# Up products of the latent attention in three rounded passes, with the queries' rotary turn as columns of their weights

**Trace summary.** One profiled execution on the slowest core, in us unless ns is written; L12 is line 12 of the kernel. 1 busy time (PEld: TensorE's weight loads), 2 busy tenths in 40 slices (PEclk: granted clock), 3 DMA queues, 4 the chain that ended last, 5 costly groups with the idle time before them and its releaser, 6 DMA issues.

```text
span 1469.4 us, 22957 instructions
## 1 busy us (share of the span) xinstructions
PE 1424.5 (97%) x9653; PEld 990.3 (67%) x9659; DVE 668.9 (46%) x1057; ACT 467.1 (32%) x774; POOL 27.5 (2%) x37
## 2 busy tenths in 40 slices
PE   6999999999999999999999999999999999999998
PEld 3975754544445444444434459999999778988886
DVE  5787631100111001101001029888888676777775
ACT  3534321111111111111111134433354254454544
POOL 0011000000000000000000000000020000000000
PEclk9999999999999999999999999999999999999999
DMA  9949999999999999999999997888768730455651
GB/s 371 376 174 410 427 415 406 416 426 431 428 427 432 428 423 432 428 426 432 428 426 431 427 390 241 311 307 308 248 215 285 265 115 25 163 172 179 203 189 57
DMA packets 110502, 481.07 MB, mean 327 GB/s; under 512 B 3896, under 2 KB 51257, under 8 KB 89713
## 3 DMA queue, kind: packets, MB, share of 16 engines
q1 hardware_dynamic: 108896, 476.72, 82.0%
q0 software_dynamic: 736, 2.31, 0.4%
q10 hardware_dynamic: 817, 1.25, 0.2%
HBM read 479.21 MB, written 1.06 MB: 327 GB/s over the span
## 4 chain that ended last, share of the span: by engine, by line
PE 76%; DMA 15%; DVE 5%; ACT 2%; issue 1%; SPq 0%; ACTq 0%; DVEq 0%
PE psum L1774 17%; DMA arena<-in_w_up_dram 13%; PE psum L1796 8%; PE psum L2029 7%; PE psum L1898 5%; PE psum L1893 5%; PE psum L1913 4%; PE psum L1960 4%; PE psum L1747 3%; PE psum L1729 3%; PE psum L1448 3%; PE psum L1906 3%; PE psum L1888 2%; DMA arena<-in_w_in_dram 2%; PE psum L1637 2%
## 5 line engine op out<-in xcount | busy, mean ns | idle before, releaser
L1774 PE MATMUL psum<-arena,mixT 128*64 128x384 f32 x2016 | 333.9, 489 | 17.5 <-DMA arena<-in_w_up_dram 9.7
L1774 PEld LDWEIGHTS psum<-arena,mixT 128*64 128x64 f32 x2016 | 144.3, 137 | 208.7 <-issue 184.0
L2628 DVE TENSOR_TENSOR mixT<-small,psum 128x384 f32<-128x384 f32 x32 | 26.4, 826 | 491.3 <-PE psum L1774 491.3
L1796 PE MATMUL psum<-arena,small 128*64 128x512 f32 x768 | 171.9, 596 | 0.0
L1796 PEld LDWEIGHTS psum<-arena,small 128*64 128x64 f32 x768 | 52.3, 137 | 96.2 <-issue 94.4
L2703 DVE TENSOR_TENSOR ff_w_lo<-arena,ffn_w_hi 128x2048 fp32r<-128x2048 f32 x43 | 98.2, 2284 | 0.0
L1898 PE MATMUL psum<-ff_x_parts,ff_w_lo 128*128 128x256 f32 x704 | 91.8, 283 | 0.6 <-DVE ff_w_lo L2703 0.6
L1898 PEld LDWEIGHTS psum<-ff_x_parts,ff_w_lo 128*128 128x128 f32 x704 | 88.7, 191 | 3.0 <-DVE ff_w_lo L2703 1.2
L1094 ACT ACTIVATE small<-psum 128x384 f32<-128x384 f32 x32 | 15.8, 493 | 211.3 <-PE psum L1782 211.3
L1124 ACT ACTIVATE ffn_w_hi<-arena 128x2048 fp32r<-128x2048 f32 x43 | 81.9, 1906 | 0.0
L1893 PE MATMUL psum<-ff_x_parts,ffn_w_hi 128*128 128x512 f32 x336 | 80.3, 391 | 0.0
(11 more groups left out here) (417 smaller groups left out, 1982.8 us busy)
## 6 DMA issues: line engine op xcount, KB each, us to landing
arena<-in_w_gate_dram SPq DMA_DIRECT2D x31, 3072.0 KB, 29.9
arena<-in_w_up_dram SPq DMA_DIRECT2D x31, 3072.0 KB, 32.1
arena<-in_w_down_dram SPq DMA_DIRECT2D x31, 3072.0 KB, 28.1
arena<-in_ffn_w_in_dram SPq DMA_DIRECT2D x43, 1024.0 KB, 7.6
arena<-in_w_ada_dram SPq DMA_DIRECT2D x18, 2048.0 KB, 12.5
arena<-in_w_mod_dram SPq DMA_DIRECT2D x11, 2048.0 KB, 13.8
arena<-in_w_in_dram SPq DMA_DIRECT2D x11, 2048.0 KB, 11.4
arena<-in_ffn_w_out_dram SPq DMA_DIRECT2D x22, 1024.0 KB, 5.0
```

Of the source, the lines that this page charges most:

```text
L1774: last = pe.matmul(b[64 * half:64 * half + 64, 0:HALF_E], lhsT=xeT[:, k, u * SLOTS:(u + 1) * SLOTS], rhs=w[:, k, half * HALF_E:(half + 1) ...
L1796: last = pe.matmul(bank[6][64 * half:64 * half + 64, :], lhsT=hiddenT[:, f % 3, 64 * (f // 3):64 * (f // 3) + 64], rhs=down[:, f, half * 5 ...
```

**Old kernel.**

| | us |
|---|---|
| three runs, median (lowest to highest) | 1471.24 (1471.12 to 1472.61) |
| the profiled execution | 1471.19 |
| its span, first to last instruction | 1469.4 |
| TensorE busy | 1424.5 |
| VectorE busy | 668.9 |
| ScalarE busy | 467.1 |

**Computes.**

```python
cq = rmsnorm(q_lat, q_norm)                       # 256 tokens x 256
q = (cq @ w_uq).reshape(B, S, MLA_HEADS, MLA_NOPE + MLA_ROPE)      # 8 heads of 64 + 32
q_nope, q_pe = q[..., :MLA_NOPE], q[..., MLA_NOPE:]
ckv = rmsnorm(kv_lat, kv_norm)                    # 256 tokens x 128
kv = (ckv @ w_ukv).reshape(B, S, MLA_HEADS, MLA_NOPE + MLA_V)
k_nope, v = kv[..., :MLA_NOPE], kv[..., MLA_NOPE:]
...
q_pe = rope(q_pe, cos[:, :, None, :], sin[:, :, None, :])
k_pe = rope(k_pe_raw, cos, sin)

def rope(x, cos, sin):
    half = x.shape[-1] // 2
    x1, x2 = x[..., :half], x[..., half:]
    return jnp.concatenate([x1 * cos - x2 * sin, x1 * sin + x2 * cos], axis=-1).astype(x.dtype)
```

**Change tried.** The up products are done in three rounded passes. ScalarE rounds the normed latents (`lat_hi`) and the up weights (`uq_hi`, `ukv_hi`), VectorE makes `lat_lo`, `uq_lo` and `ukv_lo`. The query weights are laid out as 128 columns per head in place of 96: the 32 more are the rotary columns in turned order, the first half with its sign changed, so the product gives the turned rows on partitions 96 to 127. The four jobs `pe_rot` go. VectorE multiplies these rows with the sine straight out of the job's bank into `turned_q`; for this the sine stands on partitions 96 to 127 too, which is one more activation early in the kernel. On ScalarE the rounding of the up weights stands ahead of the sigmoid of `z_ga3`. On VectorE the last eight `ada_steps` ahead of the query jobs become three there and five behind the copy of the keys, and the lo parts for `z_gb0_2` and `z_gb1_2` go behind the four query jobs. Semaphores are merged to make room: `mg_sums` and `mg_spread` become two counts of `mg_products`, and `lat_ready` the first count of `lat_parts` (hunks that do only this are left out below).

```diff
@@ -67,7 +67,7 @@
...
         + [f"mla_{qk}{i}" for i in range(4) for qk in "qk"] + ["mla_v0", "mla_v1", "z_gb0_2"]
-        + [f"pe_rot{i}" for i in range(4)] + ["kpe_rot", "z_gb1_2", "z_gb2_2", "col_ada", "z_gb3_2"]
+        + ["kpe_rot", "z_gb1_2", "z_gb2_2", "col_ada", "z_gb3_2"]
         + [f"branch_{ab}{i}" for ab in "ab" for i in range(4)] + [f"out2_{i}" for i in range(4)])
@@ -244,6 +244,12 @@
...
         mid_w_hi = [rounded(f"mid_w_hi{q}", RING * SLOT_W + q * 1024, 2048 if q % 2 == 0 else 1024) for q in range(4)]
+        uq_hi, uq_lo = rounded("uq_hi", 0, 2048, hT_at), rounded("uq_lo", 0, 2048, mixT_at)
+        MLA_SLOT = PLACE[("mid", "mla_up")][0]
+        ukv_hi = rounded("ukv_hi", MLA_SLOT * SLOT_W + 2560, 1024)
+        ukv_lo = rounded("ukv_lo", MLA_SLOT * SLOT_W + 1536, 1024)
+        lat_hi = rounded("lat_hi", (RING + 1) * SLOT_W + 3072, 3 * T).rearrange("p (c t) -> p c t", c=3)
+        lat_lo = rounded("lat_lo", 0, 3 * T, small_at).rearrange("p (c t) -> p c t", c=3)
         merged_parts = rounded("merged_parts", 4 * SLOT_W, 2 * KD * T).rearrange("p (k s t) -> p k s t", k=KD, s=2)
@@ -476,6 +482,15 @@
...
                                              lambda h, b: ca_v[:, b, 64 * h:64 * h + 64], ca_bias, 4))}
+
+        uq_raw, ukv_raw = ring(MLA_SLOT)[:, 0:1536], ring(MLA_SLOT)[:, 1536:2560]
+
+        def by_head(w, width):
+
+            return w.rearrange("p (a n) -> p a n", n=width)
+
+        turned_q = [small[:, 768 + 512 * i:1280 + 512 * i].rearrange("p (a t) -> p a t", a=2)[64:96, :, :] for i in range(2)] \
+            + [squares[64:96, 4 + 2 * i:6 + 2 * i, :] for i in range(2)]
 
@@ -909,6 +924,7 @@
...
             act.wait_ge(sem("angles_ready"), 1)
+            nc.scalar.activation(rope_cs[96:128, 0, :], angle[64:96, 2, :], ACT.Sin)
             nc.scalar.activation(rope_cs[64:96, :, :], angle[64:96, 2:4, :], ACT.Sin).then_inc(sem("rope_ready"), 1)
@@ -1223,10 +1239,19 @@
...
                 take_by_act(f"z_cav{i}", ca_v[:, :, 256 * i:256 * i + 256], ACT.Copy)
+            act.wait_ge(sem("lat_parts"), 1)
+            nc.scalar.activation(lat_hi, latT, ACT.Copy).then_inc(sem("mla_hi"), 1)
             warm(ACT.Sigmoid)
...
                     round_w(f"z_ga{i + 2}")
+                if i == 3:
+                    act.wait_ge(sem("mla_up_full"), 32)
+                    nc.scalar.activation(by_head(uq_hi, 128)[:, :, 0:96], by_head(uq_raw, 96), ACT.Copy).then_inc(sem("mla_hi"), 1)
+                    nc.scalar.activation(by_head(uq_hi, 128)[:, :, 96:112], by_head(uq_raw, 96)[:, :, 80:96], ACT.Copy, scale=-1.0)
+                    nc.scalar.activation(by_head(uq_hi, 128)[:, :, 112:128], by_head(uq_raw, 96)[:, :, 64:80], ACT.Copy)\
+                      .then_inc(sem("mla_hi"), 1)
+                    nc.scalar.activation(ukv_hi, ukv_raw, ACT.Copy).then_inc(sem("mla_hi"), 1)
                 take_by_act(f"z_ga{i}", gate_aT[:, 2 * i:2 * i + 2, :], ACT.Sigmoid)
@@ -2104,24 +2129,35 @@
...
 
-            pe.wait_ge(sem("mla_up_full"), 32)
-            pe.wait_ge(sem("lat_ready"), 1)
-            both = ring(PLACE[("mid", "mla_up")][0])
-            uq = both[:, 0:1536].rearrange("p (k n) -> p k n", k=2)
-            ukv = both[:, 1536:2560].rearrange("p (k h n) -> p k h n", k=1, h=8)
+            def mla_job(name, hi, lo, cols, at, chunks):
+
+                b = open_job(name)
+                n_k = len(chunks)
+                parts = [(w.rearrange("p (k n) -> p k n", k=n_k), x) for w, x in ((hi, lat_hi), (hi, lat_lo), (lo, lat_hi))]
+                for n, (w, x) in enumerate(parts):
+                    if n == 2:
+                        pe.wait_ge(sem("lat_parts"), at)
+                    for c, (first, width) in enumerate(cols):
+                        for k in range(n_k):
+                            last = pe.matmul(b[0:width, c * T:(c + 1) * T], lhsT=w[:, k, first:first + width], rhs=x[:, chunks[k], :],
+                                             start=n == 0 and c == 0 and k == 0, stop=n == 2 and k == n_k - 1, skip_group_check=True)
+                close_job(last)
+
+            pe.wait_ge(sem("mla_hi"), 3)
+            pe.wait_ge(sem("lat_parts"), 2)
             for i in range(4):
-                linear_job(f"mla_q{i}", uq, [(192 * i, 96), (192 * i + 96, 96)], latT)
-                linear_job(f"mla_k{i}", both[:, 1536:2560].rearrange("p (k n) -> p k n", k=1),
-                           [(256 * i, 64), (256 * i + P, 64)], latT[:, 2:3, :])
+                mla_job(f"mla_q{i}", uq_hi, uq_lo, [(256 * i, P), (256 * i + P, P)], 4, (0, 1))
+                if i == 0:
+                    pe.wait_ge(sem("mla_hi"), 4)
+                mla_job(f"mla_k{i}", ukv_hi, ukv_lo, [(256 * i, 64), (256 * i + P, 64)], 5, (2,))
+            v_hi, v_lo = (w.rearrange("p (h c) -> p h c", h=8)[:, :, 64:128] for w in (ukv_hi, ukv_lo))
             for tb in range(2):
                 b = open_job(f"mla_v{tb}")
-                close_job(product(b[:, :], [latT[:, 2, tb * P:(tb + 1) * P]], [ukv[:, 0, :, 64:128]]))
+                for n, (x, w) in enumerate(((lat_hi, v_hi), (lat_lo, v_hi), (lat_hi, v_lo))):
+                    last = pe.matmul(b[:, :], lhsT=x[:, 2, tb * P:(tb + 1) * P], rhs=w, start=n == 0, stop=n == 2, skip_group_check=True)
+                close_job(last)
             z_job("z_gb0_2")
-            pe.wait_ge(sem("job_emptied"), EMPTIED_DVE["mla_q3"])
-            for i in range(4):
-                b = open_job(f"pe_rot{i}")
-                close_job(pe.matmul(b[0:96, :], lhsT=K("rot_half")[0:96, 0:96], rhs=mla_q[0:96, 2 * i:2 * i + 2, :],
-                                    start=True, stop=True))
+            pe.wait_ge(sem("job_emptied"), EMPTIED_DVE["z_kv"])
             b = open_job("kpe_rot")
@@ -2871,7 +2907,7 @@
...
                                                    in1=rstd[:, (c // 2) * T:(c // 2 + 1) * T], op0=ALU.mult, op1=ALU.mult)
-            i.then_inc(sem("lat_ready"), 1)
+            i.then_inc(sem("lat_parts"), 1)
             rest_w("z_cav1")
@@ -2879,26 +2915,35 @@
...
             rest_w("z_ga2")
+            dve.wait_ge(sem("mla_hi"), 1)
+            nc.vector.tensor_tensor(lat_lo, latT, lat_hi, ALU.subtract).then_inc(sem("lat_parts"), 1)
             ada_steps(3)
             rest_w("z_ga3")
-            ada_steps(8)
-
+            ada_steps(3)
+            dve.wait_ge(sem("mla_hi"), 2)
+            nc.vector.tensor_tensor(by_head(uq_lo, 128)[:, :, 0:96], by_head(uq_raw, 96), by_head(uq_hi, 128)[:, :, 0:96], ALU.subtract)\
+              .then_inc(sem("lat_parts"), 1)
+            dve.wait_ge(sem("mla_hi"), 3)
+            nc.vector.scalar_tensor_tensor(out=by_head(uq_lo, 128)[:, :, 96:112], in0=by_head(uq_raw, 96)[:, :, 80:96], scalar=-1.0,
+                                           in1=by_head(uq_hi, 128)[:, :, 96:112], op0=ALU.mult, op1=ALU.subtract)
+            nc.vector.tensor_tensor(by_head(uq_lo, 128)[:, :, 112:128], by_head(uq_raw, 96)[:, :, 64:80],
+                                    by_head(uq_hi, 128)[:, :, 112:128], ALU.subtract).then_inc(sem("lat_parts"), 1)
+            dve.wait_ge(sem("mla_hi"), 4)
+            nc.vector.tensor_tensor(ukv_lo, ukv_raw, ukv_hi, ALU.subtract).then_inc(sem("lat_parts"), 1)
+
+            dve.wait_ge(sem("rope_ready"), 1)
+            cos, sin = tables(rope_cs[64:96, 1, :], rope_cs[96:128, 0, :], 2)
             for i in range(4):
                 take_job(f"mla_q{i}")
-                empty_job(nc.vector.tensor_scalar(mla_q[0:96, 2 * i:2 * i + 2, :], job_wide(f"mla_q{i}")[0:96, :, :], ROPE_SCALE_2, None,
-                                                  ALU.mult))
-                if i in (1, 2):
-                    rest_w(f"z_gb{i - 1}_2")
-
-            dve.wait_ge(sem("rope_ready"), 1)
-            pe3 = pe_tmp.rearrange("p (a t) -> p a t", a=2)[64:96, :, :]
-            cos, sin = tables(rope_cs[64:96, 1, :], rope_cs[64:96, 0, :], 2)
+                nc.vector.tensor_scalar(mla_q[0:96, 2 * i:2 * i + 2, :], job_wide(f"mla_q{i}")[0:96, :, :], ROPE_SCALE_2, None, ALU.mult)
+                empty_job(nc.vector.scalar_tensor_tensor(out=turned_q[i], in0=job_wide(f"mla_q{i}")[96:128, :, :], scalar=ROPE_SCALE_2,
+                                                         in1=sin, op0=ALU.mult, op1=ALU.mult))
+            rest_w("z_gb0_2")
+            rest_w("z_gb1_2")
             for i in range(4):
-                take_job(f"pe_rot{i}")
                 q = mla_q[64:96, 2 * i:2 * i + 2, :]
-                empty_job(nc.vector.tensor_tensor(pe3, job_wide(f"pe_rot{i}")[64:96, :, :], sin, ALU.mult))
                 step(nc.vector.tensor_tensor(q, q, cos, ALU.mult))
-                step(nc.vector.tensor_tensor(q, q, pe3, ALU.add))
+                step(nc.vector.tensor_tensor(q, q, turned_q[i], ALU.add))
             b = take_job("kpe_rot")
@@ -2908,6 +2953,7 @@
...
               .then_inc(sem("mla_ready"), 1)
+            ada_steps(5)
             rest_w("z_gb3_2")
```

(8 more changed lines are left out.)

**Forecast.** The prediction took the chain into the second attention as the bound: TensorE to z_gb2_2's end, then branch_a0's rounding. With w_branch_a's late load starting that rounding 3.3 us later, 1471.2 + 3.3 = 1474.5 us, range 1472.2 to 1476.9.

**After the run.** The edit hardly moved the run time (+0.3%).

The changed kernel took 1476.4 us (median of seven executions, 1475.2 to 1479.8) against 1471.55 us of the kernel before, measured beside it (1470.9 to 1473.5): a ratio of 1.003 with a 95% interval of 1.0019 to 1.0042. It is slower, by 4.9 us, where 3.3 had been forecast. The profiled execution has a span of 1474.9 us against 1469.4.

A forecast was written before the change was run, and what follows sets the result against it.

The forecast's parts named there:

- The bound: Ahead of the second attention: w_branch_a's load, not TensorE, releases branch_a0's rounding, 3.3 us later; chance 0.72.
- TensorE's part: Up products and turn: TensorE relieved of 7.0 us, 1.8 lost on the way, z_gb2_2 done at 1177.3.
- the waits at the head: First up products: TensorE waits about 0.7 and 0.9 us for the rounded operands and remainders.
- the relief: TensorE up to the end of z_gb2_2: reached 5.2 us earlier than before.
- VectorE's sum: VectorE from mla_q3 at 1157.6 through the five moved steps: 20.2 us, so w_branch_a is issued at 1177.8.
- The landing: Load of w_branch_a, 2 MB: 8.1 us taken from issue to arrival, so it lands at 1185.9.
- the estimate was 6.8 us: Landing of w_branch_a by the skill page's formula: 6.8 us, sum +2.0 us, 1473.2; the prediction went by the rows.
- as the same, moved along: Clock between 1190 and 1200: the loss stays the same but shifts, with up to 1.5 us more as upper end.
- the chain follows whole: Behind branch_a0's rounding: ScalarE's work and VectorE's order stay the same, so the whole 3.3 us delay carries on.
- a result of 1476: Clock behind TensorE's longer gap: by the skill page's half-rate rule the sum could be 1476.

The follow-up runs named there:

- e2: The kernel before with only the last five ada17 steps moved behind the copy of the keys; 1484.53 us.
- e7: The changed kernel with the five late ada17 steps ahead of the turn of the keys instead of behind its copy; 1472.31 us.
- e4: The changed kernel with ada17's eight steps in VectorE's gaps: five early, two between query jobs, one behind the remainder for z_gb0_2; 1465.75 us.
- e5: e4 with 96 columns per head and the four turn products back, so the passes alone; 1469.83 us.
- e8: The changed kernel again, unaltered, on the second chip; 1479.89 us, ratio to before 1.0036 to 1.0069.
- e6: The changed kernel with SyncE holding the load of w_branch_b until z_gb3_2 is done; 1479.06 us.
- e3: The changed kernel with the ring slots of w_branch_a and w_branch_b exchanged, the five steps still late; 1470.66 us.
- e1: The changed kernel with all eight ada17 steps back ahead of the query jobs; 1472.37 us.

**Why the prediction was right, and where its sizes were off.**

**The bound.** Right: the rounding of branch_a0 went from TensorE to the load of w_branch_a, as forecast, and the steps moved on VectorE are the cause (e2 makes the loss with them alone; e7 shifts the rounding with their place; e4 has the passes and the turn as they are, the steps elsewhere, and is faster than before).

**TensorE's part.** Counted from the common zero, ScalarE's first rounding of the up weights began at 3.97 us (1147.23 - 1143.26) where the sum has 3.99 (1146.0 - 1142.01). The pace was 0.12 us per 256 columns, the waits at the head 0.41 and 0.64 where 0.7 and 0.9 had been counted; the first gate job of the second half began at 1160.63, z_gb2_2 was done near 1178.5 (1176.39 + 2.08). Less the 1.25 us of the common zero, that is 1177.2 against the 1177.3 of the sum. e4 shows the relief as 5.3 us where 5.2 was counted, and e5 the turn as 3.7 us of it.

**VectorE's sum.** 20.2 us behind the end of mla_q3 put the issue at 1177.8, which is 35.8 us behind the take; measured 36.0 (and 36.4 in e8).

**The landing.** This term was mis-sized: 8.1 us, a value between the rows for a load alone and one with another behind it, against 9.0. The reason given for a value in between, a load right behind it, fell in e6 and e7. The Trainium skill's page "DMA: Bandwidth & Descriptors", section "Anatomy of one DMA — SWDGE (gpsimd) path", gives about 2.0 us plus the bytes at 436 GB/s for the GpSimd path, by which the estimate was 6.8 us. It stands further off: none of the 2 MB loads read here landed in under 7.6 us.

**Behind the rounding.** From branch_a0 to the first value products it is 14.80 us before and 15.46 after, since the six products ahead of them took 1.51 us in place of 0.85, behind an idle time of 3.16 us in place of 2.06. With the issue 0.2 and the landing 0.9 us later than forecast, these 0.7 us and the forecast 3.3 make the 5.1 us to that point. But they are not a term that the prediction missed. It took the loss at the lower clock "as the same, moved along", and so it was in this profile: over 10 us from the six products on the granted clock was 0.83 before and 0.84 after (busy times by engine, before and after), and by the second value products the 0.7 us are given back (20.33 us behind branch_a0 before, 20.17 after).

```profile
1196.59:1206.59 10.00, 9.68 (x54) 5.58 (x55) 6.56 (x17) 5.45 (x21) 0.00 (x0) 0.83 0.17 66
```
```profile
1202.29:1212.29 10.00, 9.67 (x55) 5.82 (x56) 6.72 (x17) 5.44 (x21) 0.00 (x0) 0.84 0.01 3
```

So "the chain follows whole" was right here, and the excess of the trace over the forecast is the issue and the landing, 1.1 us; the medians, 4.9 us apart, hold 0.5 us more, which lies inside their interval (2.8 to 6.2). In e8 the same way took 1.3 us more than before, inside the 1.5 us that the prediction held for it. The Trainium skill's page "TensorE: Matmul & The Clock Gate", section "HAM oscillation — how this bites in real kernels", says that waits between bursts of products send the array back to half rate; the prediction weighed this with a result of 1476. The traces agree behind col_ada's wait (0.66 over 5 us in the changed kernel and in e3) and in e1 (0.51), but not behind every wait: e4's 2.05 us ahead of the six products left the clock at 1.00.

**What the prediction didn't name.** It gave no price to col_ada, which also waits for the moved steps. Counted from the common zero, z_gb3_2 ended at 1190.1 (1189.29 + 2.08 - 1.25) where the prediction had 1187.5. That costs nothing in the changed kernel, where the load is later still, but it does once the load is mended: then it is the next bound (e3).

**What to carry to other kernels.**

When steps are moved behind others on an engine, write down everything that their end releases: here a ring slot, and through it a load of 9 us that must be issued that long before its reader; and a small product in front of the scores. A move whose old place and new place both cost (e1, e2) calls for splitting the moved work over the engine's own gaps, which the timeline lists as its idle times: that turned +4.9 into -5.8 us. And a wait of TensorE of 2 to 5 us should be priced twice, by its own length and with the products behind it at the lower clock level: both were seen here.

**What the runs showed of the hardware that was not expected.**

- The same load of 2 MB into the same slot, with nothing ahead of it in the queue, took 9.0 us in the changed kernel and 7.6 in e4; what stands behind it in the queue doesn't tell which.
- An idle time of 2.4 us ahead of col_ada was followed by a granted clock of 0.66 over the next 5 us in the changed kernel and e3, and of 0.52 and 0.50 in e8 and e6, while the two waits of 0.41 and 0.64 us at the head of the passes were not (1.00 over 1140 to 1180 of the changed kernel). In between it went either way: ahead of the same six products, 2.06 us were followed by 0.83 over 10 us in the kernel before, 2.05 to 2.07 us by 1.00 in e1, e4 and e5.
- Programs that are the same line for line up to an instruction reach it at moments up to 2.8 us apart (the take of z_ga2 at 1141.40 to 1144.15 in the changed kernel, profiled twice, and its six versions, at 1142.01 and 1144.32 in the kernel before and e2), nearly as much as the effect that was forecast. A common zero close ahead of the change made differences of 0.1 to 0.3 us readable in single profiles.
